# The last expert pair's rows placed by TensorE, and the final sums rearranged

## What was changed

- GpSimd no longer scatters the rows of pair 15. VectorE builds a one-hot matrix from the token numbers of these 128 rows, and TensorE multiplies it with the rows (`place_last`): the result, in PSUM, is a tile of tokens that has the pair's rows in their places and zero elsewhere.
- `y_dram` is filled with zeros early in the kernel (four writes from the zeroed block `Vbd`), since rows of pair 15 stay unwritten. The writes wait for GpSimd's constants and stand ahead of the weight units 2 to 5 in SyncE's queue.
- The loads of the row tiles wait for the scatters up to pair 14. SyncE's stand behind the last weights in its queue, ScalarE's wait until the third quarter of the last down weights has landed. They go to another place of SBUF.
- For each prompt tile VectorE adds the placed rows and then the second-choice rows. The sample tile is summed in PSUM by TensorE: the placed rows plus a product of the two loaded tiles with a matrix of two identities. The order of the tiles is 0, 1, 2, sample, 3.
- The final gain is loaded as one row (4 KB, not broadcast to 128) ahead of the last up weights; TensorE spreads it over 128 rows between the last pair's gate and up, and ScalarE copies it to SBUF.

```diff
-        banks = [ctx.enter_context(nc.psum_tensor(f"bank{i}", [P, 512], F32)) for i in range(6)]
+        all_banks = ctx.enter_context(nc.psum_tensor("banks", [P, 6, 512], F32))
+        banks = [all_banks[:, i, :] for i in range(6)]
...
-        yg = [[area(1024 * (2 * t + k), 1024) for k in range(2)] for t in range(NT)]
+        ROWS = 28672
+        yg = [[area(ROWS + 1024 * (2 * t + k), 1024) for k in range(2)] for t in range(NT)]
+        count_i = area(ROWS + 10240, TOK, dt=I32)
+        count = area(ROWS + 10240 + TOK, TOK)
+        hot_last = area(ROWS + 10240 + 2 * TOK, TOK)
+        two_rows = area(ROWS + 10240 + 3 * TOK, DEC)
+        yg_both, out_last = yg[SAMPLE]
...
+        placed = [all_banks[:, 0:2, :], all_banks[:, 3:5, :], all_banks[:, 2:6:3, :], all_banks[:, 0:2, :], pair[0:DEC, :, :]]
+        FINAL_ORDER = (0, 1, 2, SAMPLE, 3)
...
                 if i == PAIRS - 1:
                     from_rows_by_quarters(banks[0], w[0:2], late_ld[0], SP_.g_full)
+                    pe.wait_ge(gf_ld, 16)
+                    for half in range(2):
+                        ins = mm(pair[:, half, :], ones[0:1, :], gfin[0:1, 512 * half:512 * (half + 1)], start=True, stop=True)
+                    ins.then_inc(gf_full, 1)
...
+            pe.wait_ge(hot_last_ready, 1)
+
+            def place_last(t, half, first, last):
+
+                t0, rows = TILES[t]
+                return mm(placed[t][0:rows, half, :], hot_last[:, t0:t0 + rows], yS[(PAIRS - 1) % 2][:, 512 * half:512 * (half + 1)],
+                          start=first, stop=last)
+
+            for t in range(SAMPLE):
+                if t == 3:
+                    pe.wait_ge(part_added, 1)
+                for half in range(2):
+                    if t == 0:
+                        pe.wait_ge(SP_.y_cp, 2 * PAIRS - 1 + half)
+                    ins = place_last(t, half, True, True)
+                ins.then_inc(f_full, 1)
+            pe.wait_ge(gf_ready, 1)
+            for half in range(2):
+                place_last(SAMPLE, half, True, False)
+            pe.wait_ge(two_ready, 1)
+            pe.wait_ge(yg_ld[SAMPLE], 32)
+            for half in range(2):
+                ins = mm(placed[SAMPLE][:, half, :], two_rows, yg_both[:, 512 * half:512 * (half + 1)], start=False, stop=True)
+            ins.then_inc(f_full, 1)
...
+            sp.wait_ge(pool_c, 2)
+            y_flat = y_dram.rearrange("(p r) n -> p (r n)", p=P)
+            for c in range(4):
+                sp.dma_start(y_flat[:, 2304 * c:2304 * (c + 1)], area(OZ, 2304)).then_inc(y_zero, 16)
             for u in range(2, 6):
                 load_unit(u)
...
                     for which in range(3):
+                        if which == 1:
+                            sp.wait_ge(SP_.y_cp, 2 * (PAIRS - 2))
+                            sp.dma_start(gfin[0:1, :], a["final_norm_g"].rearrange("(o n) -> o n", o=1)).then_inc(gf_ld, 16)
                         load_quarters(which, e, over)
-            sp.wait_ge(SP_.y_cp, 2 * (PAIRS - 2))
-            sp.dma_start(gfin, a["final_norm_g"].rearrange("(o n) -> o n", o=1).broadcast_to([P, D])).then_inc(gf_ld, 16)
             sp.wait_ge(y_st[0], 16 * (PAIRS // 2))
-            sp.wait_ge(y_st[1], 16 * (PAIRS // 2))
+            sp.wait_ge(y_st[1], 16 * (PAIRS // 2 - 1))
             for t, (t0, rows) in enumerate(TILES):
-                sp.dma_start(yg[t][0][0:rows, :], y_dram[t0:t0 + rows, :]).then_inc(yg_ld[t], 16)
-            for t, (t0, rows) in enumerate(TILES):
-                sp.wait_ge(fin_ready, t + 1)
+                dst = yg[t][0] if t < SAMPLE else yg_both[0:DEC, :]
+                sp.dma_start(dst, y_dram[t0:t0 + rows, :]).then_inc(yg_ld[t], 16)
+            for done, t in enumerate(FINAL_ORDER):
+                t0, rows = TILES[t]
+                sp.wait_ge(fin_ready, done + 1)
                 dst = y_prompt[0, t0:t0 + rows, :] if t < SAMPLE else y_sample[0]
-                sp.dma_start(dst, yg[t][0][0:rows, :]).then_inc(fin_st, 16)
+                sp.dma_start(dst, yg[t][0] if t < SAMPLE else out_last[0:rows, :]).then_inc(fin_st, 16)
...
+                    po.wait_ge(y_zero, 64)
...
             for i in range(PAIRS):
+                if i == PAIRS - 1:
+                    g.iota(count_i, pattern=[[1, TOK]], base=0, channel_multiplier=0).then_inc(count_ready, 1)
+                    g.tensor_tensor(two_rows, ident[:, 0:DEC], ident[:, DEC:2 * DEC], ALU.add).then_inc(two_ready, 1)
+                    break
                 po.wait_ge(SP_.y_cp, 2 * i + 2)
                 scatter(yS[i % 2], to_row[:, i:i + 1], y_st[i % 2])
...
-            for t, (_, rows) in enumerate(TILES):
-                po.wait_ge(fssq, t + 1)
+
+            for done, t in enumerate(FINAL_ORDER):
+                rows = TILES[t][1]
+                po.wait_ge(fssq, done + 1)
                 inv_std(rstd[0:rows, 17 + t:18 + t], ssq[0:rows, 17 + t:18 + t], D).then_inc(frstd, 1)
-                po.wait_ge(frstd, t + 1)
+                po.wait_ge(frstd, done + 1)
...
+                if i == PAIRS - 1:
+                    act.wait_ge(gf_full, 1)
+                    f(gfin.rearrange("p (h n) -> p h n", h=2), pair[:, :, :], ACT.Copy).then_inc(gf_ready, 1)
...
+            act.wait_ge(late_ld[2][2], 32)
             act.wait_ge(y_st[0], 16 * (PAIRS // 2))
-            act.wait_ge(y_st[1], 16 * (PAIRS // 2))
+            act.wait_ge(y_st[1], 16 * (PAIRS // 2 - 1))
             for t, (t0, rows) in enumerate(TILES):
-                act.dma_start(yg[t][1][0:rows, :], y_dram[TOK + t0:TOK + t0 + rows, :]).then_inc(yg_ld[t], 16)
-            for t, (_, rows) in enumerate(TILES):
-                act.wait_ge(fsum, t + 1)
-                f(yg[t][1][0:rows, :], yg[t][0][0:rows, :], ACT.Square, accum_out=ssq[0:rows, 17 + t:18 + t]).then_inc(fssq, 1)
+                dst = yg[t][1] if t < SAMPLE else yg_both[DEC:2 * DEC, :]
+                act.dma_start(dst, y_dram[TOK + t0:TOK + t0 + rows, :]).then_inc(yg_ld[t], 16)
+            for t in FINAL_ORDER:
+                rows = TILES[t][1]
+                scratch = yg[t][1] if t < SAMPLE else out_last[0:rows, :]
+                if t < SAMPLE:
+                    act.wait_ge(fsum, t + 1)
+                    total = yg[t][0].rearrange("p (h n) -> p h n", h=2)
+                else:
+                    act.wait_ge(f_full, NT)
+                    total = placed[t]
+                f(scratch.rearrange("p (h n) -> p h n", h=2), total, ACT.Square, accum_out=ssq[0:rows, 17 + t:18 + t]).then_inc(fssq, 1)
...
+                n.step(ts(last_tok, got[:, 0, PAIRS - 1:PAIRS], float(NOROW), None, ALU.add))
...
+                if i == PAIRS - 1:
+                    ve.wait_ge(count_ready, 1)
+                    n.link(v.tensor_copy(count, count_i))
+                    ts(hot_last, count, last_tok, None, ALU.is_equal).then_inc(hot_last_ready, 1)
                 drain_rows(SP_, i, 0, yS[i % 2], xg[i % 3], xm_ready, table[:, 3, i:i + 1])
...
-            ve.wait_ge(gf_ld, 16)
-            for t in range(NT + 1):
-                if t < NT:
-                    rows = TILES[t][1]
-                    o = yg[t][0][0:rows, :]
-                    ve.wait_ge(yg_ld[t], 32)
-                    tt(o, o, yg[t][1][0:rows, :], ALU.add).then_inc(fsum, 1)
-                if t >= 1:
-                    rows = TILES[t - 1][1]
-                    o = yg[t - 1][0][0:rows, :]
-                    ve.wait_ge(frstd, t)
-                    stt(out=o, in0=o, scalar=rstd[0:rows, 16 + t:17 + t], in1=gfin[0:rows, :], op0=ALU.mult,
-                        op1=ALU.mult).then_inc(fin_ready, 1)
+
+            def halves(x):
+                return x.rearrange("p (h n) -> p h n", h=2)
+
+            def add_rows(t):
+
+                ve.wait_ge(yg_ld[t], 32)
+                ve.wait_ge(f_full, t + 1)
+                tt(halves(yg[t][0]), halves(yg[t][0]), placed[t], ALU.add).then_inc(part_added, 1)
+                ve.wait_ge(part_added, t + 1)
+                tt(yg[t][0], yg[t][0], yg[t][1], ALU.add).then_inc(fsum, 1)
+
+            def finish(t):
+
+                rows = TILES[t][1]
+                total = halves(yg[t][0]) if t < SAMPLE else placed[t]
+                out = yg[t][0] if t < SAMPLE else out_last[0:rows, :]
+                ve.wait_ge(frstd, FINAL_ORDER.index(t) + 1)
+                stt(out=halves(out), in0=total, scalar=rstd[0:rows, 17 + t:18 + t], in1=halves(gfin[0:rows, :]), op0=ALU.mult,
+                    op1=ALU.mult).then_inc(fin_ready, 1)
+
+            for t in range(3):
+                add_rows(t)
+            ve.wait_ge(gf_ready, 1)
+            finish(0)
+            add_rows(3)
+            for t in (1, 2, SAMPLE, 3):
+                finish(t)
```

More of the change, by code:

```diff
@@ L340, in encoder @@
         ocol = fixed(4)
+        last_tok = fixed(1)
         slot_i = ints[:, 0:2 * NT].rearrange("p (k t) -> p k t", k=2)
@@ L408, in encoder @@
         over_done = sem("over_passes_done")
-        gf_ld = sem("final_gain_loaded")
```

(4 more changed lines are left out.)

## What the kernel has to compute

```python
def hier_moe(h, ...):                      # h (576, 1024)
    ...                                    # group and expert scores, softmax
    top_v, top_i = lax.top_k(elog_g, TOP_K)            # 2 experts per token
    gate = jax.nn.softmax(top_v, axis=-1) * g_w[:, None]
    ...
    hb = jax.nn.silu(xb @ w_gate[e]) * (xb @ w_up[e])  # 1024 -> 512
    y = hb @ w_down[e]                                 # 512 -> 1024
    ...                                    # summed over a token's 2 experts

x = x + hier_moe(rms_norm(x, ln_ffn), ...)
y = x * rsqrt(mean(x * x) + EPS) * final_norm_g        # the two main outputs
```

## Baseline

| what | value |
|---|---|
| time, median of 3 runs (lowest to highest) | 1158.1 us (1156.26 to 1159.6) |
| the profiled execution: its own time, its span | 1156.35 us, 1154.6 us |
| busy share: TensorE (PE), VectorE (DVE), ScalarE (ACT), GpSimd (POOL) | 89%, 40%, 16%, 10% |
| mean granted clock of TensorE, share of full speed | 0.963 |
| DMA moved, GB/s, slices 24 to 38 of 40 (28.9 us each) | 374, 427, 427, 426, 428, 427, 425, 428, 425, 427, 426, 427, 425, 428, 419 |
| the same, slices 39 and 40 | 343, 253 |
| shares of the chain of work that ended last | PE 75%, DMA 10%, DVE 7%, issue 4%, SyncE's queue 3% |

### Profiler output for the unedited kernel

The page is one execution under the profiler, slowest core; times in us unless marked ns, Lnnn a source line. Parts: engine busy times, 40 slices in busy tenths (PEclk is TensorE's granted clock), DMA queues, the critical chain, the costliest instruction groups (busy, mean ns, idle before and its releaser), DMA issues.

```text
span 1154.6 us, 11513 instructions
## 1 busy us (share of the span) xinstructions
PE 1030.2 (89%) x4532; PEld 540.6 (47%) x4532; DVE 460.0 (40%) x774; ACT 185.9 (16%) x486; POOL 112.2 (10%) x168
## 2 busy tenths in 40 slices
PE   6999999999999999999999699988876899887780
PEld 3577744555445546777657333333332233333320
DVE  4169645563665024003226753333232233322324
ACT  0156233433122200113101010000000000000001
POOL 1200001132005100000000010000000000100002
PEclk9999999999999999999999699999998899999995
DMA  8221130312232533203075899999999999999987
GB/s 256 73 74 49 43 133 1 119 68 82 74 110 72 210 146 146 73 9 138 1 297 198 306 374 427 427 426 428 427 425 428 425 427 426 427 425 428 419 343 253
DMA packets 56692, 277.50 MB, mean 240 GB/s; under 512 B 13376, under 2 KB 15296, under 8 KB 44352
## 3 DMA queue, kind: packets, MB, share of 16 engines
q1 hardware_dynamic: 43792, 256.01, 55.1%
q10 hardware_dynamic: 7808, 11.32, 2.8%
q0 software_dynamic: 5040, 9.45, 2.2%
HBM read 273.34 MB, written 18.61 MB: 253 GB/s over the span
## 4 chain that ended last, share of the span: by engine, by line
PE 75%; DMA 10%; DVE 7%; issue 4%; SPq 3%; another core or an unknown queue 1%; ACT 0%; POOL 0%; ACTq 0%; DVEq 0%; POOLq 0%
PE bank L500 23%; PE bank L887 14%; PE bank L488 13%; PE bank L877 8%; DMA arena<-in_exp_w_down_dram 6%; SPq L1098 3%; PE bank L504 3%; PE bank L750 2%; PE score_pair L724 2%; DMA arena<-in_exp_w_up_dram 1%; PE bank L638 1%; DVE arena L1686 1%; DMA arena<-expert_rows 1%; PE score_pair L554 1%; PE bank L588 1%
## 5 line engine op out<-in xcount | busy, mean ns | idle before, releaser
L500 PE MATMUL bank<-arena 128*128 128x512 f32 x640 | 284.5, 598 | 2.7 <-DMA arena<-in_w_in_dram 1.9
L887 PE MATMUL bank<-arena 128*64 128x512 f32 x1024 | 234.6, 615 | 40.5 <-issue 38.9
L500 PEld LDWEIGHTS bank<-arena 128*128 128x128 f32 x640 | 119.6, 191 | 146.6 <-issue 145.1
L887 PEld LDWEIGHTS bank<-arena 128*64 128x64 f32 x1024 | 82.8, 141 | 189.4 <-issue 188.2
L488 PE MATMUL bank<-arena 128*128 128x288 f32 x640 | 156.1, 407 | 0.0
L877 PE MATMUL bank<-arena 128*64 128x512 f32 x512 | 119.2, 620 | 20.8 <-DMA arena<-in_exp_w_down_dram 12.2
L488 PEld LDWEIGHTS bank<-arena 128*128 128x128 f32 x640 | 121.4, 190 | 33.8 <-issue 0.4
L1309 ACT ACTIVATE arena<-bank 128x512 f32<-128x512 f32 (+6 forms) x135 | 61.6, 492 | 376.6 <-PE bank L500 110.3
L877 PEld LDWEIGHTS bank<-arena 128*64 128x64 f32 x512 | 38.8, 142 | 90.1 <-issue 75.1
L1532 ACT ACTIVATE arena<-bank,arena 128x512 f32<-128x512 f32 x17 | 11.7, 687 | 426.2 <-PE bank L887 379.8
L2059 DVE SCALAR_TENSOR_TENSOR arena<-bank,arena 128x512 f32<-128x512 f32 x34 | 25.5, 751 | 105.0 <-PE bank L877 96.8
(11 more groups left out here) (300 smaller groups left out, 933.3 us busy)
## 6 DMA issues: line engine op xcount, KB each, us to landing
arena<-in_exp_w_gate_dram SPq DMA_DIRECT2D x30, 2048.0 KB, 31.9
arena<-in_exp_w_up_dram SPq DMA_DIRECT2D x29, 2048.0 KB, 33.7
arena<-in_exp_w_down_dram SPq DMA_DIRECT2D x28, 2048.0 KB, 35.1
arena<-in_w_in_dram SPq DMA_DIRECT2D x7, 2048.0 KB, 8.5
out_dram<-arena SPq DMA_DIRECT2D x4, 1024.0 KB, 10.4
arena<-in_w_mem_k_dram SPq DMA_DIRECT2D x2, 2048.0 KB, 10.3
arena<-in_w_mem_v_dram SPq DMA_DIRECT2D x2, 2048.0 KB, 8.4
arena<-in_w_out_dram SPq DMA_DIRECT2D x2, 2048.0 KB, 12.7
```

Of the source, the lines that this page charges most:

```text
L500: ins = mm(b[:, :], x, w[:, k, :], start=k == 0, stop=k == KC - 1)
L887: ins = mm(bank[own, :], xgT[:, k, own], w[j][:, k, :], start=k == 0, stop=k == KC - 1)
```

## Timing with the edit

Run time stayed within half a per cent, down by 0.43%.

| | before | the change |
|---|---|---|
| time, median of 7 runs | 1158.53 us (1155.49 to 1159.6) | 1153.75 us (1151.4 to 1155.35) |
| ratio to before, 95% interval | | 0.9957 (0.9946 to 0.9967) |
| profiled execution: time, span | 1156.35, 1154.6 us | 1151.4, 1149.6 us |
| last drain's end, and from there to the end | 1126.17, 28.43 us | 1125.96, 23.64 us |

The change is faster by 0.43%, 4.8 us between the medians. In the two traces 4.8 us of the spans' 5.0 lie behind the last pair's drain (28.43 against 23.64 us).

A forecast was written before the change was run, and what follows sets the result against it. The weight stream sets the pace until the last drain, then VectorE: first tile about 1127.2, 16.7 us of sums to 1143.9, 3.8 behind, span 1147.7 against 1154.6, gain 6.9. Predicted 1151.3 us, range 1148.0 to 1155.0.

The forecast's parts named there:

- rows loaded under the last pair's work: Before the final sums: row loads wait only for the previous pair's scatter, so they follow the last weights instead of 1129.65.
- Work moved into gaps: Last pair, TensorE: spreading the gain row, two products of 1.8 us together, falls into waits for the up quarters.
- Zeroing is free: Early in the kernel: 4.7 MB of zeros start near 36 us, DMA nearly idle, unit 2 only issued at 47.96.
- the feared slow zeroing: Early writes at a quarter of stream rate hold unit 2 about 12 us beyond slack: time 1163; slower overall had 0.06.
- Lengths of the new operations: Tail: 0.88 us per placing product, first tile about 1127.2, additions 1.22 us, VectorE products 1.28, 3.8 behind the last product.
- the feared half clock: TensorE falls to half its clock while placing, which would leave about 2 us of the gain; no chance of its own.
- 4.7 MB of rows at the weight stream's rate: Behind the last weights: row loads take 11 us, to about 1132, ahead of the sums that need them.
- VectorE's additions and products: Final sums: eight additions of 1.22 us and five products of 1.28 us with small gaps make 16.7 us, to 1143.9.
- The stream's 425 to 428 GB/s: Weight stream: said to set the pace at this rate over the last 490 us, untouched by the change.

## Looking back

### Why the prediction was right, and which step missed

The prediction was 1151.3 us (1148.0 to 1155.0), faster by 6.9 us; measured were 1153.75 us, faster by 4.8 us. Direction and range held, the gain was sized about 2 us too high. Its own sum, 6.9 us off 1158.1, gives 1151.2.

- **The main cause, rows loaded under the last pair's work: held.** Before the change the rows could only be loaded when the last scatter had landed; the first final sum started 8.7 us after the last drain, now 1.4 us after it. With the loads alone held back until the last drain, and all else as in the change, the kernel took 1158.76 us, 0.9994 of before (0.9984 to 1.0004): no gain that can be told from none, where the whole change had 0.9957 (0.9946 to 0.9967). In the traces the early loads are worth 3.3 of the 4.8 us behind the drain (26.96 us without them, 23.64 with), and the rest of the change together 1.5 (28.43 to 26.96). Leaving out the scatter and its landing (3.5 us) gives less than that by itself: with late loads the first sum came 3.7 us nearer to the drain, but from there to the end of the last product it took 18.1 us and not 16.3, with TensorE waiting 4.83 us for the sample tile's rows, and the last store took 0.4 us more.
- **Work moved into gaps: held.** The two products that spread the gain row took 1.98 us between gate and up; the up product then ran through for 7.10 us and ended at 1113.92, where it ended at 1114.14 before, when TensorE waited for quarters.
- **Zeroing is free: held; the feared slow zeroing, at a quarter of the stream's rate, did not come.** The writes moved 393 GB/s from 36 to 48 us, when DMA was idle before (1 GB/s), and the next weight unit behind them in the queue was issued at 47.86 us, before at 47.96. (How the feared delay came to 12 us and no more, no row shows.)
- **Lengths of the new operations: held.** Placing a tile took two products of 0.89 us (7.10/8) at full clock; the first sum began at 1127.39, against 1127.2 by the prediction. VectorE's additions took 1.22 us from PSUM as from SBUF, the products 1.28. The end behind the last product was 3.86 us, against 3.8. TensorE's clock stayed at 1.00 through the placing, so the feared half clock did not come there.
- **The step that missed: 4.7 MB of rows at the weight stream's rate, landed by 1132, ahead of the sums.** The last rows landed at 1137.08, 5.1 us later. About 1.2 us of it comes from the start: the 11 us were counted from 1121, and the last weights landed at 1122.2. Behind these the rows took 14.9 us, where they took 11.4 when no packet was slow: 3.5 us more (see what slowed the rows, below). VectorE waited 0.49 and 1.28 us for tiles; TensorE waited 2.92 us for the sample tile and then took 3.13 us for a product that takes 1.9 at full clock, as the granted clock fell to 0.50, the lower of its two levels (1.2 GHz), about 0.5 us after the product began. ScalarE's squares of the sample tile come ahead of tile 3's, so both were late, and the last product ended at 1145.74 and not at 1143.9.
- **A second miss hid a part of the first, by luck: VectorE's additions and products were sized 1.1 us too long.** They were to take 16.7 us with small gaps. Where no wait for rows was left, they took 15.62 us from the first one's start to the last one's end; in the change, with its waits, 18.35. So late rows cost about 2.7 us, the sizing gave 1.1 back, and the span came out 1.9 us over the forecast (1149.6 against 1147.7).
- **A reading that was off, with nothing resting on it.** The stream's 425 to 428 GB/s were said of the last 490 us; the page has them in 13 slices of 28.9 us, 376 us.
- **What slowed the rows: the sample tile's two loads, which go to 64 partitions each.** From 1128 to 1130 the DMA engines were fully busy and moved 266 GB/s. In all, 341 packets of 4 KB took over 220 ns instead of 160, though the sample tile has only 128, so packets of other tiles were slow too. With the same bytes in one load to 128 partitions, of other rows, no packet was slow: the longest took 172 ns, the last rows landed 11.4 us after the last weights, not 14.9, TensorE did not wait, and the stretch behind the drain was 20.86 us, not 23.64. With all row loads on one queue, 64-partition loads included, the slow packets stayed (240 GB/s at full share), and so did TensorE's wait (2.67 us); the stretch behind the drain was 22.93 us. The times do not tell these two runs apart: 1151.43 us, 0.9934 of before (0.9917 to 0.9950), with the load to 128 partitions, and 1152.29 us, 0.9933 (0.9917 to 0.9950), with one queue. Nor were they timed side by side with the change. So what the slow packets cost, 2.8 us behind the drain, is read from single traces; how much of it the kernel's time would give back stays open.

The kernel before had shown this slowness, and the prediction did not read it. Its windows, when the last prompt rows and then the sample rows were being loaded (in the second, the first output store, issued at 1140.15, was under way too):

```profile
1138.00:1140.00 2.00, 0.00 (x0) 0.00 (x0) 2.00 (x2) 1.04 (x2) 0.23 (x1) 0.50 1.01 414
...
1142.00:1144.00 2.00, 0.00 (x0) 0.00 (x0) 1.61 (x2) 0.67 (x2) 1.26 (x3) 0.50 1.05 209
```

DMA is full in both stretches, at 414 GB/s and then at half of it, 209. Both sample loads went to partitions 0 to 63 there; in the change one goes to 0 to 63 and the other to 64 to 127. The Trainium skill, "SBUF — State Buffer", section "Door 1: The DMA port swizzle (why [64,N] ≈ [32,N])", says that partitions 0 to 63 reach 8 of the 16 DMA ports, 196 GB/s against 328 for 128 partitions at 1 MiB. The trace agrees in kind: about half the rate.

### What to carry to other kernels

Ask of a round trip through memory at the end what may start before it: here most of the gain came from loading what was already final, with the last part added on chip, and less from saving the scatter itself. When a transfer is sized by a stream's rate, look in the windows for stretches in which the DMA share is full and the rate is low, and see which load is in flight; a tile on half of the partitions can hold back all that shares the engines with it. Lay such a tile over all partitions, or put it where nothing waits for it. (The run with 128 partitions loaded other rows, so the sample's sums were not the kernel's; one load that brings the right rows, and another place in the order, were not run.)

### What the runs showed of the hardware that was not expected

- Slow packets spread: in the change the first-choice sample load was in one queue while the other queue still carried 128-partition tiles, and the rate of both together fell to 266 and 213 GB/s from 1128 on; 341 packets were slow, where the sample tile has 128. Without 64-partition loads both queues together kept 397 to 410 GB/s for as long as the engines had packets.
- Under a long stream the DMA engines drift apart. In the change the 16 landing records of one 2 MB weight load lie within 1.0 us at 596 us, and 4.0 us apart at 1087. The last down quarter (two loads, one behind the other) spread from 1116.6 to 1122.2, and a load queued behind inherits that: with all rows on one queue the first tile's two loads spread over 5.87 us, as the last quarter ahead of them (5.88). Before, the first tile's two loads, started with idle engines, landed within 1.0 us (1133.8 to 1134.8). So a tile behind a stream is there when the slowest engine is, and the mean rate promises it too early.
- TensorE's clock stayed at 1.00 through the placing and through 2.92 us of waiting, and fell to 0.50 (1.2 GHz) half a microsecond into the product that came then, in the trace of the change.
